# One layer of a hybrid encoder on eight cores: a gate product ahead of the held row additions, and output buffers of their own for the last three tiles

## The chip, the cores and the metric

The kernel runs on the 8 cores of one Trainium2 chip. Each core has a matmul engine (TensorE, "PE" in the profile), VectorE ("DVE"), ScalarE ("ACT"), GpSimd ("POOL") and a sync engine ("SP") that issues most transfers. The cores work independently: each takes half of one batch entry's 4096 rows, and no data passes between cores. The metric is the time on the device of the slowest core in microseconds. Every core executes the same program on data of the same shapes.

## The reference

For each of 4 batch entries with 4096 rows of width 1024:

```
z = rmsnorm(x) @ W_in              # q, k, v, gate_attn, B, C, h_conv, gate_conv
o_A = SubLN(softmax(q1 k1' / 8 + bias) v - lambda * softmax(q2 k2' / 8 + bias) v) * silu(gate_attn)
o_B = B * conv3(C * h_conv) * silu(gate_conv)
x1  = x + concat(o_A, o_B) @ W_out
x2  = x1 + sigmoid(rmsnorm(x1) @ W_g) * (p @ W_p)
out = rmsnorm(x2)
```

Attention has 4 heads with two score matrices each and a bias that falls with the distance. A core computes 2048 rows of `out`, which are 16 tiles of 128 rows (tile 0 to 15), and for them needs the keys and values of all 4096 rows.

## The kernel before, in words

**Stages.** First come the projections. Then a long middle part walks over 429 attention tiles, two per turn: scores on the matmul engine (L961), the exponential on ScalarE (L1453), the product with the values on the matmul engine (L990). Attention is cut into 16 units (head, block of 512 rows), of which the last is number 15, head 1 of rows 1536 to 2047, which belong to tiles 12 to 15. Between the attention tiles the planner places other work: gates, the convolution, and for rows whose units are done the output stage. What isn't placed by then runs in the tail, after the last attention tile.

**The output stage of a tile t** consists of these steps, each for two halves of 512 columns where `half` is in its key:

- `y` (matmul, L859): the product with `W_out`; for tiles 12 to 15 without the chunk of the last unit, so 7 matmuls. `x1` (VectorE, L1353) adds it to the input row. `y_last` (one matmul, L859) and `x1_last` (VectorE, L1360) add the missing chunk.
- `sq3` or `sq3_last` (ScalarE, L1483 for the last four tiles), `eps3` and `rstd3` (GpSimd, L1621 and L1628), `x1n` (VectorE, L1369), and a transposing transfer `x1_t` (sync queue, L1678): the norm of the row and its transpose.
- `pg` (8 matmuls, L1048) and `tanh_pg` (ScalarE, L1477): the gate; `pp` (2 matmuls, L1058) and `gated` (VectorE, L1377): gate times projection.
- `x2` (VectorE, L1383), `sq4` (ScalarE, L1467), `eps4` and `rstd4` (GpSimd), `out` (VectorE, L1389), `store` (sync queue, L1683).

**The end of the last unit.** Its sums are taken out of PSUM (`evac`, VectorE, L1213). Then follow `recip` (L1241), `end_c2`, `end_a`, `end_sum`, `end_sq`, `end_eps` (VectorE, L1245 to L1271), `end_rstd` (GpSimd, L1594), `end_on` (VectorE, L1276), `o_t` (four transposing matmuls, L998), and `mix_a` (VectorE, L1288), which multiplies with the gate and on which every `y_last` waits.

**What sets the order.** A planner in Python writes one list of steps, and each engine executes its own steps of this list in order. Steps wait on semaphores that count the steps of a kind. The list `turns` holds what is still to be placed. In the tail one turn is taken after another, each followed by the steps that are due (`later` gives the delay in turns).

**PSUM banks.** In the tail the eight banks are handed out in a ring. A product waits until the step that empties the bank's previous content is done (`EMPTIED`): a bank of `y` by `x1`, of `pg` by `tanh_pg`.

**Output buffers.** `tanh_pg`, `gated`, `x2` and `out` of a tile work in one buffer of 4 KB per partition, `GP[t % 3]`. So from tile 3 on `tanh_pg` waits until the store of tile t - 3 has landed:

```
            if t >= NGP:
                act.wait_ge(*ld.out(t - NGP))
```

## Time and profile before

| | before |
|---|---|
| three timed runs | 853.28, 853.23 and 852.11 us, median 853.23 us |
| span of the slowest core in the profiled execution (core 7) | 848.8 us |
| spans of the other cores | 845.2 to 848.2 us |
| profiled execution's own time | not listed beside the three; its span is 4.4 us under their median |
| busy share of PE, DVE, ACT, POOL | 91%, 49%, 64%, 28% |
| last attention product on core 7 | about 792 us |

A span runs from the first to the last instruction of a core, and the time of a run is some microseconds longer. All times in rows are microseconds from the span's start. A row of a view in order of time names the engine, the line of the kernel, the operation, the output and inputs by the names of their tensors, and how many instructions it merges. Where the engine was idle before it, the idle time and what ended it stand in brackets. HT, KT, VA, QT, SGA and ZONE are regions of SBUF that several tensors share; psS, psA and psR are the PSUM banks.

### The profile page before, as it was taken

The numbers are of one execution on the slowest core, as the hardware profiler recorded it, in microseconds if no ns is written. First come the engines' busy times: TensorE is split into PE (matmuls) and PEld (weight loads), VectorE is DVE, ScalarE is ACT, GpSimd is POOL, SyncE is SP. The second block draws the span as 40 slices with busy tenths as digits, with TensorE's granted clock in tenths as the row PEclk, the third lists the DMA queues.
The fourth block names the chain that finished last, engine by engine and source line by source line (L and its number), as shares of the span: only waits on it lengthen the run. The fifth ranks groups of instructions, "written<-read, shape, count | busy, mean of one in ns | idle before, by whom it ended". The sixth has DMA issues, their size and how long they took to land.

```text
span 848.8 us, 18039 instructions; the slowest of 8 cores (845.2 to 848.8 us)
## 1 busy us (share of the span) xinstructions
PE 769.4 (91%) x6216; PEld 419.7 (49%) x6216; DVE 414.6 (49%) x680; ACT 543.3 (64%) x677; POOL 236.9 (28%) x336
## 2 busy tenths in 40 slices
PE   1999989999999899999989999899999999999893
PEld 0544435565555455555544455555555555554441
DVE  2953434322336645456458657234343344334677
ACT  2444347786556677677555556787878788887143
POOL 2566632322000322230233451304210413040021
PEclk9999999999999899999999999999999999999997
DMA  8960446421520110031000262511222032151033
GB/s 212 278 186 1 74 112 142 91 57 26 100 52 1 26 26 2 22 110 21 1 2 1 51 94 75 108 25 43 58 76 64 13 76 100 55 133 39 26 75 124
DMA packets 46838, 58.97 MB, mean 69 GB/s; under 512 B 35488, under 2 KB 35616, under 8 KB 45472
## 3 DMA queue, kind: packets, MB, share of 16 engines
q1 hardware_dynamic: 43872, 43.66, 18.4%
q0 software_dynamic: 2880, 14.16, 9.8%
q8 instruction: 54, 0.88, 0.4%
q14 instruction: 32, 0.26, 0.1%
HBM read 55.19 MB, written 8.39 MB: 75 GB/s over the span
## 4 chain that ended last, share of the span: by engine, by line
PE 64%; DVE 10%; issue 8%; ACT 7%; DMA 6%; POOL 3%; SPq 0%; DVEq 0%; ACTq 0%; POOLq 0%
PE psR L854 21%; PE psA L990 15%; PE psS L961 10%; PE psR L859 5%; PE psS L854 5%; ACT ZONE L1453 4%; PE psR L1048 3%; DMA ZONE<-x 2%; DMA WB<-w_in 2%; DMA SGA<-x 2%; DVE ZONE L1213 1%; PE psR L1058 1%; PE psS L957 1%; DMA y<-HT 1%; POOL MIXC L1553 1%
## 5 line engine op out<-in xcount | busy, mean ns | idle before, releaser
L1453 ACT ACTIVATE ZONE<-psS,bias 128x1024 bf16<-128x1024 f32 (+3 forms) x340 | 326.6, 1008 | 103.9 <-PE psS L961 86.5
L990 PE MATMUL psA<-VA,ZONE 128*128 128x129 bf16 x3034 | 219.0, 221 | 7.4 <-DVE ZONE L1213 3.1
L990 PEld LDWEIGHTS psA<-VA,ZONE 128*128 128x128 bf16 x3034 | 191.7, 98 | 64.0 <-issue 20.0
L961 PE MATMUL psS<-QT,KT 64*128 64x512 bf16 (+3 forms) x858 | 133.4, 359 | 12.7 <-ACT ZONE L1453 10.3
L854 PE MATMUL psR<-HT,WB 128*128 128x512 bf16 x536 | 128.0, 382 | 3.8 <-DVE SGA L1288 3.0
L854 PEld LDWEIGHTS psR<-HT,WB 128*128 128x128 bf16 x536 | 47.6, 98 | 74.0 <-issue 26.9
L1453 ACT ACTIVATE ZONE<-psS,bias_own 128x1024 bf16<-128x1024 f32 (+3 forms) x69 | 65.5, 1000 | 21.8 <-PE psS L961 15.7
L961 PEld LDWEIGHTS psS<-QT,KT 64*128 64x128 bf16 x858 | 34.2, 93 | 64.2 <-issue 42.5
L1559 POOL TENSOR_SCALAR c<-rs,neglam 128x4 f32<-128x4 f32 x15 | 6.7, 447 | 200.0 <-DVE rs L1241 200.0
L1621 POOL TENSOR_SCALAR v<-ss 128x1 f32<-128x1 f32 x32 | 7.0, 220 | 174.6 <-ACT QT L1461 66.9
L1553 POOL TENSOR_TENSOR MIXC<-KT 128x512 bf16<-128x512 bf16 x32 | 35.1, 1101 | 55.5 <-ACT KT L1422 55.3
L1048 PE MATMUL psR<-HT 128*128 128x512 bf16 x168 | 43.1, 380 | 1.1 <-DVE HT L1377 0.6
L1402 ACT ACTIVATE ZONE<-ZONE 128x1024 bf16<-128x1024 f32 x24 | 25.3, 1055 | 27.5 <-DMA ZONE<-x 27.4
L1377 DVE SCALAR_TENSOR_TENSOR HT<-HT,psR 128x512 f32<-128x512 f32 x20 | 13.8, 688 | 59.2 <-PE psR L1058 59.2
L1434 ACT ACTIVATE ZONE<-ZONE 128x512 f32<-128x512 f32 x32 | 20.2, 630 | 32.5 <-DVE ZONE L1187 32.5
L1080 DVE SCALAR_TENSOR_TENSOR ZONE<-ZONE,rstd_all 128x1024 bf16<-128x1024 f32 x24 | 31.9, 1337 | 15.2 <-POOL rstd_all L1528 12.8
L1187 DVE COPY ZONE<-psR 128x512 f32<-128x512 f32 x32 | 22.1, 690 | 24.1 <-PE psR L854 23.8
L1353 DVE TENSOR_TENSOR KT<-psR,KT 128x512 f32<-128x512 f32 x16 | 11.1, 691 | 45.5 <-PE psR L859 45.5
L854 PE MATMUL psR<-HT,MIXC 128*128 128x512 bf16 x128 | 30.4, 380 | 0.0
L859 PE MATMUL psR<-KT,SGA 128*128 128x512 bf16 x109 | 28.7, 382 | 1.4 <-issue 0.6
L854 PE MATMUL psR<-MIXC,WB 128*128 128x512 bf16 (+1 forms) x152 | 28.5, 334 | 1.4 <-DMA MIXC<-ZONE 1.0
L859 PE MATMUL psR<-VA,MIXC 128*128 128x512 bf16 x112 | 28.9, 380 | 0.0
(200 smaller groups left out, 1033.7 us busy)
## 6 DMA issues: line engine op xcount, KB each, us to landing
ZONE<-x SPq DMA_DIRECT2D x24, 512.0 KB, 6.0
y<-HT SPq DMA_DIRECT2D x16, 512.0 KB, 2.6
WB<-w_in POOLq DMA_DIRECT2D x6, 1024.0 KB, 10.2
SGA<-x SPq DMA_DIRECT2D x8, 512.0 KB, 15.6
KT<-x SPq DMA_DIRECT2D x8, 512.0 KB, 4.2
VA<-x SPq DMA_DIRECT2D x8, 512.0 KB, 5.3
HT<-w_g POOLq DMA_DIRECT2D x1, 2048.0 KB, 15.0
ZONE<-w_in POOLq DMA_DIRECT2D x1, 1024.0 KB, 10.4
```

Of the source, the lines that this page charges most:

```text
L854: ins = pe.matmul(bank, lhsT=lhs(c), rhs=rhs(c), start=(c == 0), stop=(c == 7))
L859: return pe.matmul(bank, lhsT=lhs, rhs=m.WOUT[c][:, half * 512:(half + 1) * 512], start=start, stop=stop)
L961: ins = pe.matmul(m.psS[b][:, j * 512 + s0 * 128:j * 512 + s1 * 128], lhsT=m.KT[64 * j:64 * j + 64, h, kt * 128:(kt + 1) * 128], rhs=m.QT[ ...
L990: ins = pe.matmul(m.psA[bk][:, col * 129:col * 129 + 129], lhsT=m.ET[e][:, j * 512 + sb * 128:j * 512 + (sb + 1) * 128], rhs=m.VA[:, t["h" ...
L1048: ins = pe.matmul(bank, lhsT=m.X1NT[turn_slot(t)][:, c, :], rhs=m.WG[:, c, cols], start=(c == 0), stop=(c == 7))
L1080: dve.scalar_tensor_tensor(out=m.XN[k % 2], in0=m.XT[row_slot(k)], scalar=m.rstd_all[:, k:k + 1], in1=m.GMIX, op0=ALU.mult, op1=ALU.mult). ...
L1187: dve.tensor_copy(out=m.GRAW[p.raw[kind, key]], in_=m.bank[p.bank[turn, key]]).then_inc(sem[kind], 1)
L1377: dve.scalar_tensor_tensor(out=dst, in0=dst, scalar=1.0, in1=m.bank[p.bank["pp", key]], op0=ALU.add, op1=ALU.mult).then_inc(sem["gated"], 1)
L1402: act.activation(out=m.JUNK, in_=m.XT[row_slot(k)], func=AF.Square, scale=1.0 / 32.0, accum_out=m.ss_all[:, k:k + 1]).then_inc(sem["sq"], 1)
L1434: act.activation(out=m.GTH, in_=m.GRAW[p.raw[raw, key]], func=AF.Tanh, scale=0.5).then_inc(sem[kind], 1)
L1453: act.activation(out=dst.rearrange("p (j q) -> p j q", j=2)[:, :, s0:s1], in_=scores, func=AF.Exp, bias=bias, scale=1.0).then_inc(sem["exp ...
L1553: pool.tensor_tensor(out=m.SQB[square_slot(block, h, j)], in0=dst, in1=dst, op=ALU.mult).then_inc(sem["kq_sq"], 1)
```

## The change

It has three parts.

**Order at the end.** The row additions `x1` of (13, 1), (14, 0), (14, 1), (15, 0) and (15, 1) are held back in a list `late`. The first now stands behind the last unit's `end_rstd`, ahead of `end_on`; the other four stand one by one ahead of the first four `y_last` and `x1_last` pairs, so behind `o_t` and `mix_a`. `pg` (10, 0) with its `tanh_pg` is moved to the place between `mix_a` and the first `y_last`.

**Buffers.** Tiles 13, 14 and 15 get output buffers of their own in ZONE, a region that the attention no longer uses then; `row_home(t)` is 3, 4 and 5 for them. Their `tanh_pg` no longer waits for a store. The sync engine waits for six stores at the end, not for three.

**Signals.** Kinds of steps that nobody waits for (the transfers and "half", the first half of a product that is split around an attention product) no longer have a semaphore, and the 37 half products no longer signal.

```diff
-    turns, waiting, backlog, ended, gone, urgent = [], {}, [], set(), set(), []
+    turns, waiting, backlog, ended, gone, urgent, late = [], {}, [], set(), set(), [], []
...
     def y(t, half):
         p.turn_of("y", (t, half))
-        p.add("x1", (t, half))
+        if p.now >= NT // 2 + 1:
+            late.append((t, half))
+        else:
+            p.add("x1", (t, half))
...
     def y_last(t, half):
+        if late:
+            p.add("x1", late.pop(0))
         p.turn_of("y_last", (t, half))
...
     def close_last(u):
-        urgent.extend((kind, u) for kind in ("end_c2", "end_a", "end_sum", "end_sq", "end_eps", "end_rstd", "end_on"))
+        urgent.extend((kind, u) for kind in ("end_c2", "end_a", "end_sum", "end_sq", "end_eps", "end_rstd"))
...
+    def o_t_last(u):
+        if late:
+            p.add("x1", late.pop(0))
+        p.add("end_on", u)
+        o_t(u)
...
-    turns.append((False, o_t, (LAST,), ("last",)))
+    turns.append((False, o_t_last, (LAST,), ("last",)))
+    turns += output(10)[:1]
     for t in range(12, 16):
         turns += [(False, y_last, (t, half), ("last",)) for half in range(2)]
-    for t in range(10, 16):
+    turns += output(10)[1:]
+    for t in range(11, 16):
         turns += output(t)
...
-        for kind in count:
+        for kind in sorted(count.keys() - TRANSFERS):
...
+        ze, za = Carver(ZONE[:], zone_b), Carver(ZONE[:], zone_b, oacc_at)
+        self.GP += [ze.take([128, D], F32) for _ in range(2)] + [za.take([128, D], F32)]
...
+def row_home(t):
+
+    return t % NGP if t < 13 else t - 13 + NGP
...
-            ins.then_inc(sem[kind], 1)
+            if kind == "pg":
+                ins.then_inc(sem["pg"], 1)
...
-            if t >= NGP:
+            if NGP <= t < 13:
                 act.wait_ge(*ld.out(t - NGP))
-            act.activation(out=m.GP[t % NGP][:, half * 512:(half + 1) * 512], in_=m.bank[p.bank["pg", key]], func=AF.Tanh,
+            elif t == 15:
+                act.wait_ge(*done("o_b", LAST - 1))
+            act.activation(out=m.GP[row_home(t)][:, half * 512:(half + 1) * 512], in_=m.bank[p.bank["pg", key]], func=AF.Tanh,
...
-    for t in range(16 - NGP, 16):
+    for t in range(13 - NGP, 16):
         sp.wait_ge(*ld.out(t))
```

The order on the matmul engine at the end of the last unit. Before, the four transposes of `o_t` (`ident_f`), the eight `y_last` (`KT<-SGA`, one matmul each), then `pg` (10, 0) (L1048) and `pp` (10, 0) (L1058):

```order
L859 MATMUL psS1<-KT,SGA 128x512 x3
L859 MATMUL psS1<-VA,MIXC 128x512 x4
L998 MATMUL psA0<-ident_f,ZONE 128x128 x4
L859 MATMUL psA1<-KT,SGA 128x512
L859 MATMUL psA2<-KT,SGA 128x512
L859 MATMUL psR<-KT,SGA 128x512
L859 MATMUL psS0<-KT,SGA 128x512 x2
L859 MATMUL psS1<-KT,SGA 128x512 x2
L859 MATMUL psA0<-KT,SGA 128x512
L1048 MATMUL psA1<-HT 128x512 x8
L1058 MATMUL psA2<-QT,WB 128x512 x2
```

The same place after, with the line numbers of the changed kernel:

```order
L883 MATMUL psS1<-KT,SGA 128x512 x3
L883 MATMUL psS1<-VA,MIXC 128x512 x4
L1022 MATMUL psA0<-ident_f,ZONE 128x128 x4
L1073 MATMUL psA1<-HT 128x512 x8
L883 MATMUL psA2<-KT,SGA 128x512
L883 MATMUL psR<-KT,SGA 128x512
L883 MATMUL psS0<-KT,SGA 128x512 x2
L883 MATMUL psS1<-KT,SGA 128x512 x2
L883 MATMUL psA0<-KT,SGA 128x512
L883 MATMUL psA1<-KT,SGA 128x512
L1084 MATMUL psA2<-QT,WB 128x512 x2
```

The group of eight has moved from behind the eight `y_last` to the place ahead of them. The banks of the `y_last` are shifted by one.

The order on VectorE at the same place. Before, from `end_eps` (`vsq1`) and `end_on` (`rsd1`) over four `x1` and `mix_a` (`SGA`) to the first four `x1_last` (L1360) and `x1n` (12) (L1369):

```order
L1271 TENSOR_SCALAR vsq1<-ssq1 128x4
L1276 TENSOR_TENSOR ZONE<-ZONE,rsd1 128x512
L1353 TENSOR_TENSOR VA<-psS0,VA 128x512 x2
L1353 TENSOR_TENSOR VA<-psS1,VA 128x512 x2
L1288 SCALAR_TENSOR_TENSOR SGA<-psA0,sublns,SGA 128x512
L1360 TENSOR_TENSOR KT<-psA1,KT 128x512
L1360 TENSOR_TENSOR KT<-psA2,KT 128x512
L1360 TENSOR_TENSOR KT<-psR,KT 128x512
L1360 TENSOR_TENSOR KT<-psS0,KT 128x512
L1369 SCALAR_TENSOR_TENSOR QT<-KT,r3,WB 128x1024
```

After, where L1379 is `x1`, L1386 is `x1_last` and L1395 is `x1n`:

```order
L1297 TENSOR_SCALAR vsq1<-ssq1 128x4
L1379 TENSOR_TENSOR KT<-psR,KT 128x512
L1302 TENSOR_TENSOR ZONE<-ZONE,rsd1 128x512
L1314 SCALAR_TENSOR_TENSOR SGA<-psA0,sublns,SGA 128x512
L1379 TENSOR_TENSOR VA<-psS0,VA 128x512
L1386 TENSOR_TENSOR KT<-psA2,KT 128x512
L1379 TENSOR_TENSOR VA<-psS0,VA 128x512
L1386 TENSOR_TENSOR KT<-psR,KT 128x512
L1379 TENSOR_TENSOR VA<-psS1,VA 128x512
L1386 TENSOR_TENSOR KT<-psS0,KT 128x512
L1379 TENSOR_TENSOR VA<-psS1,VA 128x512
L1386 TENSOR_TENSOR KT<-psS0,KT 128x512
L1395 SCALAR_TENSOR_TENSOR QT<-KT,r3,WB 128x1024
```

`x1` (13, 1), which stood ahead of the reciprocal, now stands ahead of `end_on`, `mix_a` follows `end_on` at once, and the other four `x1` alternate with the first four `x1_last`.

On ScalarE the last seven rows stand in the same order in both: `tanh_pg` (14, 0), `sq4` (13), `tanh_pg` (14, 1), `tanh_pg` (15, 0), `sq4` (14), `tanh_pg` (15, 1), `sq4` (15). Before:

```order
L1477 ACTIVATE HT<-psA1 128x512
L1467 ACTIVATE KT,ss4<-HT 128x1024
L1477 ACTIVATE HT<-psR 128x512
L1477 ACTIVATE HT<-psS0 128x512
L1467 ACTIVATE VA,ss4<-HT 128x1024
L1477 ACTIVATE HT<-psS1 128x512
L1467 ACTIVATE VA,ss4<-HT 128x1024
```

After:

```order
L1505 ACTIVATE ZONE<-psA1 128x512
L1493 ACTIVATE KT,ss4<-ZONE 128x1024
L1505 ACTIVATE ZONE<-psR 128x512
L1505 ACTIVATE ZONE<-psS0 128x512
L1493 ACTIVATE VA,ss4<-ZONE 128x1024
L1505 ACTIVATE ZONE<-psS1 128x512
L1493 ACTIVATE VA,ss4<-ZONE 128x1024
```

No row has moved. The outputs of tiles 13 to 15 are now in ZONE, where they were in HT.

## Rows read from the trace of the kernel before

**Rows 1.** Spans by core: core, span, mean granted clock.

```profile
core 7: 848.8 us, clock 0.983
```

**Rows 2.** Busy time by stretch, core 7: stretch, length, PE, PEld, DVE, ACT, POOL, clock, DMA, GB/s.

```profile
800.00:805.00 5.00, 1.58 (x8) 0.74 (x8) 3.80 (x7) 0.00 (x0) 0.19 (x1) 0.76 0.00 0
835.00:840.00 5.00, 0.00 (x0) 0.00 (x0) 4.72 (x6) 2.77 (x7) 0.76 (x3) 0.67 0.26 105
```

**Rows 3.** Instructions in order of time, VectorE of core 7: start, us, line, operation.

```profile
794.70 0.68 DVE L1353 TENSOR_TENSOR KT<-psR,KT 128x512 f32<-128x512 f32 x1
...
800.29 0.69 DVE L1276 TENSOR_TENSOR ZONE<-ZONE,rsd 128x512 f32<-128x512 f32 x1 [1.26 <-POOL rsd L1594]
800.90 2.48 DVE L1353 TENSOR_TENSOR VA<-psS,VA 128x512 f32<-128x512 f32 x4
803.30 0.74 DVE L1288 SCALAR_TENSOR_TENSOR SGA<-psA,sublns,SGA 128x512 bf16<-128x512 f32 x1
804.94 1.29 DVE L1360 TENSOR_TENSOR KT<-psA,KT 128x512 f32<-128x512 f32 x2 [0.91 <-PE psA L859]
...
808.63 1.28 DVE L1369 SCALAR_TENSOR_TENSOR QT<-KT,r,WB 128x1024 bf16<-128x1024 f32 x1 [1.20 <-POOL r L1628]
809.83 1.28 DVE L1360 TENSOR_TENSOR VA<-psS,VA 128x512 f32<-128x512 f32 x2
...
815.94 1.28 DVE L1369 SCALAR_TENSOR_TENSOR ZONE<-VA,r,WB 128x1024 bf16<-128x1024 f32 x1
```

**Rows 4.** Instructions in order of time, GpSimd of core 7, 799 to 811 us.

```profile
799.18 1.01 POOL L1594 TENSOR_TENSOR rsd<-vsq,mhalf 128x4 f32<-128x4 f32 x1 [11.59 <-DVE vsq L1271]
...
808.83 1.13 POOL L1621 TENSOR_SCALAR v<-ss 128x1 f32<-128x1 f32 x1 [0.32 <-ACT QT L1483]
810.11 0.54 POOL L1628 TENSOR_TENSOR r<-v,mhalf 128x1 f32<-128x1 f32 x1
```

**Rows 5.** Instructions in order of time, matmul engine of core 7, 799 to 811 us.

```profile
799.11 1.03 PE L859 MATMUL psS<-VA,MIXC 128*128 128x512 bf16 x4
801.13 0.63 PE L998 MATMUL psA<-ident_f,ZONE 128*128 128x128 f32 x4 [0.99 <-DVE ZONE L1276]
804.18 1.01 PE L859 MATMUL psA<-KT,SGA 128*128 128x512 bf16 x2 [2.43 <-DVE SGA L1288]
...
807.55 2.83 PE L1048 MATMUL psA<-HT 128*128 128x512 bf16 x8
...
810.64 1.89 PE L1048 MATMUL psR<-HT 128*128 128x512 bf16 x8
```

**Rows 6.** Chain of waits, core 7, 758 to 764 us: start, us, what.

```profile
758.23 0.86 PE psR L1048 x4
759.10 0.46 PE psA L990 x8
...
763.31 0.46 PE psR L998 x4
763.93 0.76 DVE SGA L1288
```

**Rows 7.** Instructions in order of time, core 3, PE and DVE.

```profile
803.76 0.61 PE L859 MATMUL psA<-KT,SGA 128*128 128x512 bf16 x2 [2.42 <-DVE SGA L1288]
...
804.31 1.29 DVE L1360 TENSOR_TENSOR KT<-psA,KT 128x512 f32<-128x512 f32 x2 [0.70 <-PE psA L859]
```

**Rows 8.** Matmul engine of core 3 by stretch: length, busy, clock, DMA, GB/s.

```profile
802.00:804.00 2.00, 0.24 (x2) 1.00 0.00 0
```

**Rows 9.** Instructions in order of time, ScalarE of core 7, at 838 us.

```profile
838.18 0.60 ACT L1477 ACTIVATE HT<-psS 128x512 f32<-128x512 f32 x1 [2.23 <-DMA y<-HT]
```

**Rows 10.** Instructions in order of time, VectorE of core 7, `x2` of tiles 13 to 15.

```profile
833.00 1.23 DVE L1383 SCALAR_TENSOR_TENSOR HT<-HT,KT 128x1024 f32<-128x1024 f32 x1
...
836.84 1.23 DVE L1383 SCALAR_TENSOR_TENSOR HT<-HT,VA 128x1024 f32<-128x1024 f32 x1
...
841.19 1.23 DVE L1383 SCALAR_TENSOR_TENSOR HT<-HT,VA 128x1024 f32<-128x1024 f32 x1
```

More of the change, by code:

```diff
@@ L603, in emptied_scores @@
     return "exp", i
+TRANSFERS = {"load_x", "load_w", "load_gmix", "load_consts", "load_wout", "load_pt", "load_wg", "load_gains", "load_x2", "x_t", "x1_t",
+             "store", "half"}
 class Steps:
@@ L798, in __init__ @@
         self.xt, self.x1t = some("landed_xt", 2), some("landed_x1t", 6)
-        self.w, self.x, self.x2, self.stored = some("landed_w", 4), some("landed_x", NXT), some("landed_x2", NX), some("stored", NGP)
+        self.w, self.x, self.x2, self.stored = some("landed_w", 4), some("landed_x", NXT), some("landed_x2", NX), some("stored", NGP + 3)
     def weights(self, block):
@@ L816, in out @@
     def out(self, t):
-        return self.stored[t % NGP], 16 * (t // NGP + 1)
+        return self.stored[row_home(t)], 16 * (t // NGP + 1 if t < 13 else 1)
 def row_slot(k):
@@ L1031, in tensor_program @@
                 ins = mixed_rows(bank, t, half, c, c == chunks[0], c == chunks[-1])
-            ins.then_inc(sem[kind], 1)
+            if kind == "y":
+                ins.then_inc(sem["y"], 1)
         elif kind == "y_last":
@@ L1048, in tensor_program @@
                 ins = pe.matmul(bank, lhsT=m.X1NT[turn_slot(t)][:, c, :], rhs=m.WG[:, c, cols], start=(c == 0), stop=(c == 7))
-            ins.then_inc(sem[kind], 1)
+            if kind == "pg":
+                ins.then_inc(sem["pg"], 1)
         elif kind == "pp":
@@ L1373, in vector_program @@
             t, half = key
-            dst = m.GP[t % NGP][:, half * 512:(half + 1) * 512]
+            dst = m.GP[row_home(t)][:, half * 512:(half + 1) * 512]
             dve.wait_ge(*done("pp", key))
@@ L1382, in vector_program @@
             dve.wait_ge(*done("gated", (t, 1)))
-            dve.scalar_tensor_tensor(out=m.GP[t % NGP], in0=m.GP[t % NGP], scalar=0.5, in1=m.X[out_slot(t)], op0=ALU.mult,
+            dve.scalar_tensor_tensor(out=m.GP[row_home(t)], in0=m.GP[row_home(t)], scalar=0.5, in1=m.X[out_slot(t)], op0=ALU.mult,
                                      op1=ALU.add).then_inc(sem["x2"], 1)
@@ L1388, in vector_program @@
             dve.wait_ge(*done("rstd4", t))
-            dve.scalar_tensor_tensor(out=m.GP[t % NGP], in0=m.GP[t % NGP], scalar=m.r4[:, t:t + 1], in1=m.GFIN, op0=ALU.mult,
+            dve.scalar_tensor_tensor(out=m.GP[row_home(t)], in0=m.GP[row_home(t)], scalar=m.r4[:, t:t + 1], in1=m.GFIN, op0=ALU.mult,
                                      op1=ALU.mult).then_inc(sem["out"], 1)
@@ L1466, in scalar_program @@
             act.wait_ge(*done("x2", t))
-            act.activation(out=m.X[out_slot(t)].bitcast(BF16)[:, 0:D], in_=m.GP[t % NGP], func=AF.Square, scale=1.0 / 32.0,
+            act.activation(out=m.X[out_slot(t)].bitcast(BF16)[:, 0:D], in_=m.GP[row_home(t)], func=AF.Square, scale=1.0 / 32.0,
                            accum_out=m.ss4[:, t:t + 1]).then_inc(sem[kind], 1)
@@ L1682, in sync_program @@
             sp.wait_ge(*done("out", t))
-            sp.dma_start(out=m.y_d[t * 128:(t + 1) * 128, :], in_=m.GP[t % NGP]).then_inc(ld.stored[t % NGP], 16)
-    for t in range(16 - NGP, 16):
+            sp.dma_start(out=m.y_d[t * 128:(t + 1) * 128, :], in_=m.GP[row_home(t)]).then_inc(ld.stored[row_home(t)], 16)
+    for t in range(13 - NGP, 16):
         sp.wait_ge(*ld.out(t))
```

## The prediction

> **What bounds the kernel now.** I read the spans by core first, then the busy time by stretch, the instructions of each engine in order of time, and the chain of waits. The slowest core is core 7 with 848.8 us [rows 1]; the three timed runs have a median of 853.23 us, so 4.4 us lie around the span, and I leave them as they are. Up to 790 us nothing is reordered. In what follows the matmul engine is nearly idle between 800 and 805 us (1.58 us busy of 5) and no longer works from 835 to 840 us, where VectorE is busy for 4.72 us of 5 [rows 2]. So the tail is a chain through VectorE, ScalarE and GpSimd, and a matmul counts only where VectorE waits for it.
>
> The tail has two parts. In the first (794.7 to 816 us) the last attention unit is normalized, turned by the matmul engine (`o_t`), gated (`mix_a`), and its share added to rows 12 to 15 (`x1_last`). In the second, one tile of output after another is finished: `x2` on VectorE, a square on ScalarE, two small steps on GpSimd, `out` on VectorE, a store.
>
> **The change, part by part, on core 7.**
>
> *One row addition leaves the chain in front of the reciprocal.* `x1` (13, 1) stands there at 794.70 us. Four such additions begin at 800.90 us and what is behind them at 803.30 us, so one takes 2.40 / 4 = 0.60 us [rows 3]. It now stands behind `end_eps`, where VectorE idles for 1.26 us until GpSimd's power (799.18 us, 1.01 us) is done [rows 3, 4]. An addition of 0.60 us fits. Gain 0.60 us: `end_on` begins at 799.69 us and not at 800.29 us. The bounds are 0 (GpSimd slowed by the addition beside it) and 0.60 us. GpSimd's short power takes 0.54 us at 810.11 us beside VectorE's additions of the same form (809.83 us on); another GpSimd step takes 1.13 us beside `x1n` (808.63 us on), which has both its inputs in SBUF [rows 3, 4]. The addition has one input in PSUM, so I take no slowing and 0.60 us.
> The Trainium skill's page "Perfetto Trace Analysis" (section "Optimizing Scalar/DVE Operations") reminds its reader that the two engines share an SBUF read port, so spreading work over both may not help; taken alone it would put the 0.60 us back. Its page "SBUF — State Buffer" (section "Who interferes with whom") narrows this to VectorE instructions with two SBUF inputs or in the two-port modes; by that rule, with which the two GpSimd rows agree, the gain stays.
>
> *`mix_a` no longer stands behind four row additions.* The turning begins 801.13 - 800.29 = 0.84 us after `end_on` [rows 3, 5], so now at 799.69 + 0.84 = 800.53 us. The last row product of the matmul engine (799.11 us, 1.03 us long) ends at 800.14 us and does not hold it back [rows 5]. In the middle of the kernel `mix_a` begins 763.93 - 763.31 = 0.62 us after the turning [rows 6]. So here it begins at 801.15 us, 2.15 us before its 803.30 us.
>
> *The matmuls of the last unit stand behind the first gate product of tile 10, `pg` (10, 0).* From `mix_a` to the first of them it is 804.18 - 803.30 = 0.88 us [rows 3, 5], so they could begin at 802.03 us. Ahead of them now stand the eight matmuls of `pg` (10, 0), from about 801.1 us (the turning takes 0.63 us). Eight of this kind take 1.89 us (810.64 us), the end of the last lying some 0.16 us beside what follows; this very group took 2.83 us in before, mostly at the lowered clock (807.55 us) [rows 5]. These are my bounds, 1.73 and 2.7 us, and I take 1.73 us, since the engine now idles for only 0.4 us ahead of the turning. The matmuls of the last unit then begin at 802.85 us. On core 3, whose clock stayed at 1.00, VectorE's first `x1_last` begins 804.31 - 803.76 = 0.55 us behind the matmul's start [rows 7, 8]; core 7 had 804.94 - 804.18 = 0.76 us at the lowered clock. So `x1_last` begins at 803.4 us instead of 804.94 us. The filled gap isn't free: without it this would be 802.03 + 0.55 = 802.6 us.
>
> *The held additions stand between the first `x1_last`.* The first of the four is done while VectorE waits for the matmuls. The step to look at is `x1n` (12), which in before begins 808.63 - 804.94 = 3.69 us after the first `x1_last` [rows 3]. The way goes over the second `x1_last` (0.60 us later) and 3.09 us from there through ScalarE's square and GpSimd's two steps. Now the second is two places later: 1.20 + 3.09 = 4.29 us. VectorE's own seven operations up to there take 7 x 0.60 = 4.20 us, so it has no pause and the way sets it. `x1n` (12) begins at 803.4 + 4.3 = 807.7 us, 0.93 us earlier. Behind it VectorE's order is the old one, and the same squares and steps follow each `x1_last`, so 0.93 us goes through to `x1n` (15), before at 815.94 us [rows 3]. The `tanh` of tile 10 that is out of ScalarE's and VectorE's way by then adds between 0 and 0.1 us; I take 0.05 us.
>
> *Own buffers for tiles 13 to 15.* One wait for a store is seen: ScalarE idles for 2.23 us until the store of tile 12 has landed, and begins the `tanh` of tile 15 at 838.18 us [rows 9]. `x2` of tile 14 comes 836.84 - 833.00 = 3.84 us after that of tile 13, but `x2` of tile 15 comes 841.19 - 836.84 = 4.35 us after tile 14 [rows 10]. Without the wait the pace of 3.84 us is left, at which VectorE has hardly a pause: gain 0.51 us, with 0 as the other bound, if something else is late there.
>
> *Signals and waits taken or added.* 37 half groups on the matmul engine no longer signal. Such a group of four is followed by the next after 759.10 - 758.23 = 0.87 us [rows 6], where 4 x 1.73 / 8 = 0.865 us is the pace without signals: at most 5 ns each, 0.2 us in all; I take nothing. The three waits added for stores at the end of the sync queue are passed before the last store lands.
>
> **Sum.** 0.93 + 0.05 + 0.51 = 1.49 us on core 7, whose span would be 847.3 us. It has 0.2 us of this only because its clock had fallen; a core like 3 gains 1.28 us. Which core is slowest changes from run to run, so I take 1.4 us: 853.23 - 1.4 = 851.8 us.
>
> **Rivals.** A measurement of this kernel can tell about 0.2%, 1.7 us, from no change, and the sum is below that.
>
> *A, more than forecast (851.1 us).* If a signal holds up the following matmul by 20 ns, 37 of them in front of a bound matmul engine give 0.7 us. For it: the engine sets the pace there. Against it: the 0.87 us above.
> The Trainium skill's page "TensorE: Matmul & The Clock Gate" (section "The cost: per-tile semaphore tail") gives about 26 ns per increment for tiles that signal together; by that figure, an estimate, it would be 1.0 us. The row above does not agree for signals that stand apart.
>
> *B, the wait for the store hides another (852.3 us).* If `x2` of tile 15 keeps its 4.35 us, 0.51 us is missing. For it: ScalarE has a square and two `tanh` to do in the same place. Against it: at tile 14, where no store is waited for, the same work fits into 3.84 us.
>
> *C, GpSimd slowed beside the moved addition (852.4 us).* 0.60 us is missing; the two GpSimd rows speak against it.
>
> *D, slower than before: the clock falls ahead of `pg` (10, 0) (853.6 us and more).* Core 7's granted clock fell within 800 to 805 us (0.76 in the mean), behind idle time of the matmul engine; core 3's did not [rows 2, 8]. At 1.2 GHz the eight matmuls take 2 x 1.73 = 3.46 us: `x1_last` would begin at 801.1 + 3.46 + 0.76 = 805.3 us, `x1n` (12) at 809.6 us, 1.0 us later than before; with the 0.56 us won behind it the sum is +0.4 us. The change loses from the point where `pg` (10, 0) takes over 3.1 us (`x1n` (12) at 808.63 + 0.56 = 809.2 us, less 4.3 us, less 0.7 us, less 801.1 us). Against it: the idle time of 0.99 us before the turning and of 2.43 us behind it [rows 5] shrinks to 0.4 us. A later fall, among the spread out matmuls of the last unit, costs nothing at first: the second gate product of tile 10 began at 810.64 us, and VectorE wants it behind `x1n` (15) at 815.94 us [rows 3, 5].
>
> **How the numbers follow.** Forecast 0.62, A 0.12, B 0.10, C 0.06, D 0.06, anything else 0.04. The three runs before lie between 852.11 and 853.28 us, so a median has a noise of about 0.5 us; with it and the bounds above the forecast's own cases reach from 850.9 to 852.7 us. With most of A below, and B, C and the mildest of D above, the range is 850.4 to 853.4 us. Faster by over 0.2% means under 851.5 us: most of A and the lower third of the forecast, 0.36. Slower by over 0.2% means over 854.9 us: a D that lasts, or the rest, 0.05. Within 0.2%: 0.59.
>
> **What would show it.** Right: `mix_a` about 1.5 us behind `end_on`, not 3.0; the first `x1_last` 2.2 us behind `mix_a`; `x1n` (12) 4.3 us behind that; `x2` of tile 15 3.84 us behind tile 14, and no wait of ScalarE for a store. Wrong: `pg` (10, 0) over 3 us; GpSimd's power over 1.1 us; a new pause of VectorE ahead of the `x1_last` of tiles 14 and 15, whose matmuls wait until the held additions have emptied their banks; or a difference that arises before 790 us.

## The result: faster by 0.2%, at the edge of what can be told

| | before | after |
|---|---|---|
| median time, 11 runs each in turn on one chip | 852.49 us (852.11 to 854.01) | 850.68 us (849.93 to 852.07) |
| ratio of the times, 95% interval | | 0.9977 (0.9969 to 0.9986) |
| median time of the same pair once more, on another occasion | 851.91 us (27 runs) | 850.89 us (9 runs), ratio 0.9987 (0.9976 to 0.9999) |
| mean of the eight cores' spans on that occasion | 848.12 us | 846.95 us |
| the same mean on the first occasion | not recorded | 846.87 us (11 runs) |
| slowest core of the profiled execution | core 7, 848.8 us | core 1, 851.0 us |
| the tail: from the start of the last group of `evac` to the end of the span | 55.92 to 56.01 us, core 7 56.20 us | 54.77 to 54.82 us on all cores |

The forecast was 851.8 us with a range of 850.4 to 853.4 us, and the time is 850.68 us. All medians, ratios and means here and below leave out the runs in which one die was disturbed. The profiled execution of after is no typical one: its slowest core is longer than that of before although its tail is shorter (the last section says what sets its die 0 apart). So I compare distances within the tail, and not the moments. Within one kernel they agree between cores to about 0.02 us, but for one step on core 7 of before, whose clock had fallen.

The slowest core of after, with its span and its mean granted clock:

```profile
core 1: 851.0 us, clock 0.981
```

VectorE of core 1 after, in order of time (start, us, line, operation, idle time before it and what ended it). L1379 is `x1`, L1302 `end_on`, L1314 `mix_a`, L1386 `x1_last`, L1395 `x1n`, L1409 `x2`:

```profile
796.22 2.16 DVE L1239 SCALAR_TENSOR_TENSOR ZONE<-psA,fAB,ZONE 128x129 f32<-128x129 f32 x8 [0.34 <-PE psA L1014]
798.49 0.20 DVE L1267 RECIPROCAL rs<-ZONE 128x8 f32<-128x8 f32 x1
...
802.17 0.69 DVE L1379 TENSOR_TENSOR KT<-psR,KT 128x512 f32<-128x512 f32 x1
803.49 0.69 DVE L1302 TENSOR_TENSOR ZONE<-ZONE,rsd 128x512 f32<-128x512 f32 x1 [0.63 <-POOL rsd L1622]
805.14 0.75 DVE L1314 SCALAR_TENSOR_TENSOR SGA<-psA,sublns,SGA 128x512 bf16<-128x512 f32 x1 [0.96 <-PE psA L1022]
...
807.08 0.69 DVE L1386 TENSOR_TENSOR KT<-psA,KT 128x512 f32<-128x512 f32 x1 [0.58 <-PE psA L883]
...
811.36 1.28 DVE L1395 SCALAR_TENSOR_TENSOR QT<-KT,r,WB 128x1024 bf16<-128x1024 f32 x1
...
818.62 1.28 DVE L1395 SCALAR_TENSOR_TENSOR ZONE<-VA,r,WB 128x1024 bf16<-128x1024 f32 x1 [0.52 <-POOL r L1656]
...
820.61 1.23 DVE L1409 SCALAR_TENSOR_TENSOR HT<-HT,VA 128x1024 f32<-128x1024 f32 x1
...
824.23 1.28 DVE L1415 SCALAR_TENSOR_TENSOR HT<-HT,r,WB 128x1024 f32<-128x1024 f32 x1 [1.80 <-POOL r L1656]
...
826.22 1.23 DVE L1409 SCALAR_TENSOR_TENSOR HT<-HT,VA 128x1024 f32<-128x1024 f32 x1
...
831.83 1.23 DVE L1409 SCALAR_TENSOR_TENSOR HT<-HT,KT 128x1024 f32<-128x1024 f32 x1
...
835.68 1.23 DVE L1409 SCALAR_TENSOR_TENSOR ZONE<-ZONE,KT 128x1024 f32<-128x1024 f32 x1
...
839.52 1.23 DVE L1409 SCALAR_TENSOR_TENSOR ZONE<-ZONE,VA 128x1024 f32<-128x1024 f32 x1
...
843.37 1.23 DVE L1409 SCALAR_TENSOR_TENSOR ZONE<-ZONE,VA 128x1024 f32<-128x1024 f32 x1
```

GpSimd of the same core, with `end_rstd` (L1622) and `eps3` of tile 13 (L1649), and then its matmul engine, with `o_t` (L1022), `pg` (L1073) and the first `y_last` (L883):

```profile
802.38 1.01 POOL L1622 TENSOR_TENSOR rsd<-vsq,mhalf 128x4 f32<-128x4 f32 x1 [11.19 <-DVE vsq L1297]
812.75 0.19 POOL L1649 TENSOR_SCALAR v<-ss 128x1 f32<-128x1 f32 x1 [1.51 <-ACT QT L1511]
```

```profile
804.33 0.63 PE L1022 MATMUL psA<-ident_f,ZONE 128*128 128x128 f32 x4 [0.59 <-DVE ZONE L1302]
804.79 1.89 PE L1073 MATMUL psA<-HT 128*128 128x512 bf16 x8
806.52 0.38 PE L883 MATMUL psA<-KT,SGA 128*128 128x512 bf16 x1
...
820.96 2.28 PE L1073 MATMUL psR<-HT,ZONE 128*128 128x512 bf16 x8
...
826.04 1.89 PE L1073 MATMUL psS<-HT,ZONE 128*128 128x512 bf16 x8
```

Five distances carry the result, each beside its counterpart in [rows 3, 4, 5, 10]. `end_on` to `mix_a` is 805.14 - 803.49 = 1.65 us (before 3.01 us). `mix_a` to the first `x1_last` is 1.94 us (before 1.64 us on core 7, 1.44 us on the others). From there to `x1n` (12) it is 4.28 us (before 3.69 us), and to `x1n` (15) 7.26 us more (before 7.31 us). `x2` of tiles 12 to 15 follow each other in 3.85 us, and no 4.35 us is left. The gap is filled. The turning, the four transposes of `o_t`, begins 3.20 us later on this core (804.33 us) than on core 7 of before (801.13 us), so the stretch that corresponds to 800 to 805 us there is 803.2 to 808.2 us here. The matmul engine is busy for 3.54 us of it at a clock of 1.00, where it had 1.58 us at 0.76 [rows 2]. By stretch, with the columns of [rows 2]:

```profile
803.20:808.20 5.00, 3.54 (x18) 1.51 (x16) 3.17 (x5) 0.60 (x1) 0.19 (x1) 1.00 0.01 3
...
820.00:824.00 4.00, 4.00 (x17) 1.65 (x16) 2.32 (x3) 2.07 (x4) 0.61 (x2) 0.81 0.34 67
```

### The profile page after: what moved, and what is told of

The parts are those of the page before. It is cut to its first block, busy times and chain, and to the rows that moved or that the text cites. A ratio compares the mean times of both kernels' runs of the same rounds, so it can differ in the third digit from the quotient of the medians.

```text
span 851.0 us, 18038 instructions; the slowest of 8 cores (844.3 to 851.0 us)
## 1 busy us (share of the span) xinstructions
PE 772.9 (91%) x6216; PEld 421.0 (49%) x6216; DVE 414.6 (49%) x680; ACT 543.8 (64%) x677; POOL 236.4 (28%) x336
## 4 chain that ended last, share of the span: by engine, by line
PE 70%; DVE 10%; issue 8%; ACT 6%; DMA 3%; POOL 2%; DVEq 0%; ACTq 0%; SPq 0%; POOLq 0%
PE psR L878 23%; PE psA L1014 16%; PE psS L985 10%; PE psS L878 7%; PE psR L883 5%; ACT ZONE L1479 4%; PE psR L1073 3%; DMA WB<-w_in 2%; DVE ZONE L1239 1%; PE psR L1084 1%; DMA ZONE<-x 1%; PE psS L981 1%; PE psS L991 1%; PE psA L900 1%; DVE SGA L1314 1%
## 5 line engine op out<-in xcount | busy, mean ns | idle before, releaser
L1649 POOL TENSOR_SCALAR v<-ss 128x1 f32<-128x1 f32 x32 | 6.1, 190 | 175.2 <-ACT QT L1487 67.5
L1073 PE MATMUL psR<-HT 128*128 128x512 bf16 x168 | 43.1, 380 | 1.1 <-DVE HT L1403 0.6
L1379 DVE TENSOR_TENSOR KT<-psR,KT 128x512 f32<-128x512 f32 x16 | 11.1, 692 | 45.5 <-PE psR L883 45.5
L1122 DVE CAST VA<-psR 128x384 bf16<-128x384 f32 (+2 forms) x19 | 11.3, 592 | 39.9 <-PE psR L878 39.9
L883 PE MATMUL psR<-KT,SGA 128*128 128x512 bf16 x109 | 28.4, 380 | 1.2 <-DVE HT L1403 0.3
```

Source lines behind the costliest of these rows:

```text
L883: return pe.matmul(bank, lhsT=lhs, rhs=m.WOUT[c][:, half * 512:(half + 1) * 512], start=start, stop=stop)
L1073: ins = pe.matmul(bank, lhsT=m.X1NT[turn_slot(t)][:, c, :], rhs=m.WG[:, c, cols], start=(c == 0), stop=(c == 7))
```

## The experiments

The theories under test: the gain comes from the reciprocal's chain, from `mix_a` and from the buffers; the gate product in the gap, called the fill below, costs something (forecast 0.8 us); and the signals bring nothing. The rivals named a gain by the signals (A), a wait that only moves (B), a slowed GpSimd (C) and a fallen clock (D).

### The same kernel again

The first comparison gave 1.8 us between the medians, more than the sum of the steps. So the pair ran again, with no edit.

> The changed kernel once more, as the yardstick for the others. Theory T (the tail alone gives the gain): from VectorE's first step on the last unit's sums to the end of the span 54.8 us on every core, where before has 55.9 to 56.2 us, and 1.4 us less time than before (about 0.16%). Theory S (the signals that are gone give the rest): 1.9 us less, the same as in the first comparison.

Measured: 850.89 us against 851.91 us, ratio 0.9987 (0.9976 to 0.9999). Its tail is 54.78 to 54.81 us on seven cores and 54.90 us on core 6, as the first time. Between the first and the second comparison the gain of medians goes from 1.8 to 1.0 us while the tail doesn't move. The mean of the cores' spans, which depends less on one core, is 848.12 us before and 846.95 us after in this comparison: 1.2 us. The tail is shorter by the same 1.2 us (1.4 us on core 7). What follows is that the change gives 1.2 us. The rest of the first comparison's 1.8 us lies ahead of the tail, where the last group of `evac` begins anywhere between 788.6 and 798.2 us, from one core and execution to the next.

### Only the signals

```diff
-        for kind in count:
+        for kind in sorted(count.keys() - TRANSFERS):
...
-            ins.then_inc(sem[kind], 1)
+            if kind == "pg":
+                ins.then_inc(sem["pg"], 1)
```

These edits (with the list of those kinds, `TRANSFERS`, and the same edit for `y`) were put on the kernel before.

> The kernel before with only the signals of the half products and the unused semaphores removed. Theory T: no change, within 0.05%, and a tail of 55.9 to 56.2 us. Theory S: 0.5 us or more faster, and the whole of it before the last attention tile.

Measured: 851.94 us against 851.91 us, ratio 1.0002 (0.9990 to 1.0013), mean span 848.02 us against 848.12 us. The tail is 55.96 to 56.30 us, that of before within 0.1 us. Rival A finds nothing for it: its 0.7 us would be 0.9992, which lies just within the interval of the ratio. The mean span moved by 0.1 us only, and from the spread of the runs' mean spans this difference is uncertain by some 0.4 us, an estimate, so 0.7 us is unlikely. The page "TensorE: Matmul & The Clock Gate" of the Trainium skill (section "The cost: per-tile semaphore tail") has about 26 ns per increment where every tile of a packed group signals; 37 of them would be 1.0 us by that figure, an estimate, or a ratio of 0.9989. That lies just outside the interval.

The three new buffers each take a semaphore for their stores, and the signals part gives back those of the kinds that nobody waits for. Whether the buffers would work without it is not shown: that version was not run.

### Without the gate product in the gap

```diff
     turns.append((False, o_t_last, (LAST,), ("last",)))
-    turns += output(10)[:1]
     for t in range(12, 16):
         turns += [(False, y_last, (t, half), ("last",)) for half in range(2)]
-    turns += output(10)[1:]
-    for t in range(11, 16):
+    for t in range(10, 16):
         turns += output(t)
```

> The changed kernel without the gate product in the gap: pg (10, 0) stands behind the eight matmuls of the last unit again, the held additions and the buffers stay. Theory T: these matmuls start when mix_a is done, 0.88 us after it begins, and the first x1_last comes 0.5 us earlier (3.1 us after end_on instead of 3.6 us), x1n (12) too, and the tail is 0.4 to 0.5 us shorter than that of the changed kernel: 54.35 us. Rival K (the gap has to be filled so that the clock stays up): the matmul engine falls to half clock in it, and the first x1_last comes no earlier, the tail is 54.8 us or longer.

Measured: 849.40 us, ratio 0.9978 (0.9965 to 0.9992). The tail is 54.34 to 54.45 us, 0.4 us shorter than with the product, on all cores. VectorE of its slowest core, 3 (L1300 `end_on`, L1312 `mix_a`, L1384 `x1_last`), and its matmul engine by stretch (length, busy, granted clock, DMA share, GB/s):

```profile
801.23 0.69 DVE L1300 TENSOR_TENSOR ZONE<-ZONE,rsd 128x512 f32<-128x512 f32 x1 [0.63 <-POOL rsd L1620]
802.88 0.75 DVE L1312 SCALAR_TENSOR_TENSOR SGA<-psA,sublns,SGA 128x512 bf16<-128x512 f32 x1 [0.96 <-PE psA L1020]
...
804.33 0.69 DVE L1384 TENSOR_TENSOR KT<-psA,KT 128x512 f32<-128x512 f32 x1
...
808.61 1.28 DVE L1393 SCALAR_TENSOR_TENSOR QT<-KT,r,WB 128x1024 bf16<-128x1024 f32 x1
```

```profile
804.00:806.00 2.00, 1.06 (x5) 0.98 0.02 4
806.00:808.00 2.00, 1.02 (x2) 0.50 0.00 0
```

The first `x1_last` comes 1.45 us behind `mix_a` without a pause, where it was 1.94 us. So the product in the gap costs 0.49 us in this kernel, and not the 0.8 us that I had put down. Without it the granted clock drops to 0.50, the 1.2 GHz level, at about 806 us here. It does so on every core, beginning between 800 and 806 us, for 3.4 to 6.8 us. With the fill it did so on three of the eight cores in the first profile of after and on two in the second, and later. In this kernel the lowered clock costs nothing, as the matmul engine is still ahead of VectorE.

### One addition, the fill alone, a doubled fill, no buffers

The next four kernels have one profiled execution each. A single time says nothing at this size; their traces say where each piece starts. The first is the kernel before with `x1` (13, 1) alone behind `end_rstd`:

```diff
-        p.add("x1", (t, half))
+        if (t, half) != (13, 1):
+            p.add("x1", (t, half))
...
-        urgent.extend((kind, u) for kind in ("end_c2", "end_a", "end_sum", "end_sq", "end_eps", "end_rstd", "end_on"))
+        urgent.extend((kind, u) for kind in ("end_c2", "end_a", "end_sum", "end_sq", "end_eps", "end_rstd"))
+        urgent.extend([("x1", (13, 1)), ("end_on", u)])
```

> The kernel before with one edit: x1 (13, 1) stands ahead of end_on and not ahead of the reciprocal. Theory H (the addition had covered 0.19 us in which the reciprocal would have waited for the last evac anyway): end_on comes 0.40 us earlier against the first evac (7.27 us, not 7.67 us), all behind it has its old distances, the tail is 0.4 us shorter, 55.5 to 55.8 us. Rival C (GpSimd's power is slowed beside it): GpSimd's instruction takes over 1.01 us, or starts later behind end_eps than in before.

```profile
793.40 2.16 DVE L1215 SCALAR_TENSOR_TENSOR ZONE<-psA,fAB,ZONE 128x129 f32<-128x129 f32 x8 [0.35 <-PE psA L992]
795.66 0.20 DVE L1243 RECIPROCAL rs<-ZONE 128x8 f32<-128x8 f32 x1
...
799.34 0.69 DVE L1355 TENSOR_TENSOR KT<-psR,KT 128x512 f32<-128x512 f32 x1
800.67 0.69 DVE L1278 TENSOR_TENSOR ZONE<-ZONE,rsd 128x512 f32<-128x512 f32 x1 [0.63 <-POOL rsd L1596]
```

These are `evac`, `recip`, the addition and `end_on`. `evac` to `end_on` takes 7.27 us, before 7.67 us: the gain is 0.40 us and not 0.60 us, and the tail is 55.51 to 55.79 us. The missing 0.20 us is at the reciprocal. It begins 795.66 - 793.40 = 2.26 us behind the start of `evac`. On the other cores it is 2.26 or 2.27 us. In the kernel before the addition began 2.08 us behind it and the reciprocal 0.60 us later:

```profile
792.62 2.16 DVE L1213 SCALAR_TENSOR_TENSOR ZONE<-psA,fAB,ZONE 128x129 f32<-128x129 f32 x8 [0.35 <-PE psA L990]
794.70 0.68 DVE L1353 TENSOR_TENSOR KT<-psR,KT 128x512 f32<-128x512 f32 x1
795.30 0.19 DVE L1241 RECIPROCAL rs<-ZONE 128x8 f32<-128x8 f32 x1
```

The last of the eight `evac` instructions lets the addition begin at 794.70 us. The addition, which reads something else, starts 2.08 us behind the start of `evac`; the reciprocal in its place starts only 2.26 to 2.27 us behind it. The likely reason is that it reads what `evac` writes and waits for its semaphore. The addition covered this 0.19 us. Rival C falls in the same stretch: GpSimd's power takes 1.01 us beside the addition, as it did with VectorE idle in [rows 3, 4]:

```profile
799.55 1.01 POOL L1596 TENSOR_TENSOR rsd<-vsq,mhalf 128x4 f32<-128x4 f32 x1 [11.19 <-DVE vsq L1273]
```

The Trainium skill's page "SBUF — State Buffer" (section "Who interferes with whom") states that a VectorE instruction with at most one SBUF input, outside the two-port modes, does not contend with GpSimd. The 1.01 us agrees.

The second is the kernel before with `pg` (10, 0) in the gap and nothing else:

```diff
+    turns += output(10)[:1]
     for t in range(12, 16):
...
-    for t in range(10, 16):
+    turns += output(10)[1:]
+    for t in range(11, 16):
```

> The kernel before with one edit: pg (10, 0) and its tanh stand between mix_a and the first matmul of the last unit. Theory T: they fit into the 2.4 us in which the matmul engine waited for mix_a, so mix_a comes 3.00 us behind end_on as in before, the first x1_last 1.44 us behind it on every core (before had 1.65 us on the core whose clock had fallen), and the tail is that of before or up to 0.2 us shorter. Rival (the filled gap was the gain): the first x1_last comes over 0.5 us earlier.

Measured: the distances are those of before on a core with its clock up (7.67, 3.00, 1.44, 3.68 us), and the tail is 55.86 to 56.11 us. By itself the fill gives nothing but the 0.05 us of the early `tanh` and the 0.2 us of a core whose clock would have fallen. It costs nothing either, as four additions of VectorE lie beside it.

The third has both gate products of tile 10 in the gap:

```diff
-    turns += output(10)[:1]
+    turns += [output(10)[0], output(10)[2]]
     for t in range(12, 16):
         turns += [(False, y_last, (t, half), ("last",)) for half in range(2)]
-    turns += output(10)[1:]
+    turns += [output(10)[1], output(10)[3]]
```

> The changed kernel with both gate products of tile 10 ahead of the matmuls of the last unit, 16 matmuls and not 8. Theory T: each eight there beyond what mix_a takes puts the chain back by their 1.73 us, so the first x1_last comes 3.66 us behind mix_a and not 1.93 us, and the tail is 1.7 us longer than that of the changed kernel, 56.5 us. Rival (VectorE's held additions take the room): under 1 us longer.

```profile
806.64 0.69 DVE L1386 TENSOR_TENSOR KT<-psR,KT 128x512 f32<-128x512 f32 x1 [2.31 <-PE psR L883]
...
817.59 0.68 DVE L1403 SCALAR_TENSOR_TENSOR HT<-HT,psS 128x512 f32<-128x512 f32 x1
818.20 1.28 DVE L1395 SCALAR_TENSOR_TENSOR ZONE<-VA,r,WB 128x1024 bf16<-128x1024 f32 x1
```

Here the wait for the matmuls is 2.31 us, and the first `x1_last` comes 3.65 us behind `mix_a` (802.99 us), 1.7 us more than in after: one more product costs its own length. Yet the tail is only 0.95 us longer, at 55.72 to 55.93 us, where 56.5 us were expected. The other 0.79 us comes back because `gated` (10, 1) (the row of 817.59 us) is now placed ahead of `x1n` (15), where VectorE had waited 0.52 us for GpSimd in after (the row of 818.62 us), and `x2` of tile 10 follows 1.20 us behind `x1n` (15) instead of 1.99 us. The expectation had not seen this. So a product moved forward pays back at its consumer, if that fits into a pause.

Two products in the gap did not keep the clock up: it was at 0.50 on all eight cores for 3.4 to 6.8 us, beginning between 806 and 810.5 us, without a cost. With the one product of the second kernel it fell on no core there.

The fourth is after with the three old buffers:

```diff
 def row_home(t):
 
-    return t % NGP if t < 13 else t - 13 + NGP
+    return t % NGP
...
-            if NGP <= t < 13:
+            if t >= NGP:
                 act.wait_ge(*ld.out(t - NGP))
-            elif t == 15:
-                act.wait_ge(*done("o_b", LAST - 1))
...
-    for t in range(13 - NGP, 16):
+    for t in range(16 - NGP, 16):
         sp.wait_ge(*ld.out(t))
```

> The changed kernel with the three shared output buffers of before. Theory T: ScalarE waits for the store of tile 12 again, x2 of tile 15 comes 4.3 to 4.4 us behind that of tile 14 and not 3.85 us, the steps before it keep their distances, and the tail is 0.5 us longer, 55.3 us. Rival B: no difference.

```profile
841.09 0.60 ACT L1503 ACTIVATE HT<-psS 128x512 f32<-128x512 f32 x1 [2.22 <-DMA y<-HT]
```

The wait for the store is back (2.22 us of ScalarE, as in [rows 9]), `x2` of tile 15 comes 4.34 to 4.45 us behind that of tile 14, and the tail is 55.28 to 55.39 us, 0.5 us longer. The buffers are worth their 0.50 us, and rival B falls.

### A better version: `out` of tiles 10 and 11 later

The rows of after show `x2` of tiles 10, 11 and 12 at 5.61 us from each other, the later ones at 3.85 us. Between the first ones VectorE waits 1.80 us for GpSimd ahead of an `out` (the row of 824.23 us; the next is the same). Tiles from 12 on have their `out` five turns later, tiles 10 and 11 only two.

```diff
-            p.later(2 if t < 12 else 5, ("out", t), ("store", t))
+            p.later(2 if t < 10 else 5, ("out", t), ("store", t))
```

> The changed kernel with out and store of tiles 10 and 11 placed five turns later and not two, as those of tiles 12 to 15 are. Theory T (the last output tiles are bound by a loop over VectorE, ScalarE and GpSimd, in which out waits for the square of its own tile and holds up the gated product of the next): x2 of tiles 11 and 12 come 3.85 us after the one before and not 5.61 us, the tail is 3.5 us shorter (51.3 us), the time about 847.2 us. Rival P (the matmul engine with 4.3 us per tile becomes the bound): the steps are 4.3 us apart towards the end, and the tail is only 1.5 to 2.5 us shorter.

Measured: 847.07 us, ratio 0.9934 (0.9915 to 0.9954), and 848.80 us, ratio 0.9959 (0.9943 to 0.9974), in a repetition. `x2` of its slowest core, 6:

```profile
819.96 1.23 DVE L1409 SCALAR_TENSOR_TENSOR HT<-HT,VA 128x1024 f32<-128x1024 f32 x1
...
823.80 1.23 DVE L1409 SCALAR_TENSOR_TENSOR HT<-HT,VA 128x1024 f32<-128x1024 f32 x1
...
827.65 1.23 DVE L1409 SCALAR_TENSOR_TENSOR HT<-HT,KT 128x1024 f32<-128x1024 f32 x1
```

All steps are 3.84 or 3.85 us, and the tail is 51.23 to 51.41 us on all cores, 3.5 us shorter (2 x 1.76). The repetition has the same tail, 51.26 to 51.44 us:

> The kernel with out of tiles 10 and 11 placed later and pg (10, 0) in front, once more, as the yardstick on the same chip: tail 51.3 us on every core, time 4.7 us under that of before.

Its mean span is 844.05 us where the first had 842.93 us. The tail repeats to 0.1 us and the time does not; what differs lies ahead of it. Against the kernel before, the tail is 4.7 us shorter; the two ratios stand for 5.6 and 3.5 us, around that.

Does the fill pay once the steps are this short?

```diff
-            p.later(2 if t < 12 else 5, ("out", t), ("store", t))
+            p.later(2 if t < 10 else 5, ("out", t), ("store", t))
...
     turns.append((False, o_t_last, (LAST,), ("last",)))
-    turns += output(10)[:1]
     for t in range(12, 16):
         turns += [(False, y_last, (t, half), ("last",)) for half in range(2)]
-    turns += output(10)[1:]
-    for t in range(11, 16):
+    for t in range(10, 16):
         turns += output(t)
```

> Both edits on the changed kernel that shortened its tail: out of tiles 10 and 11 five turns later, and pg (10, 0) behind the matmuls of the last unit. Theory T: they act at different places and add, the tail is 50.85 us (54.79 less 3.5 and less 0.43), the time 5.1 us under that of before. Rival P (the matmul engine, which now starts its products 0.4 us to 1.7 us later against VectorE's steps, becomes the bound): x2 of tiles 14 and 15 are over 3.85 us apart, and the tail is 51.2 us or more.

Measured: 847.52 us, ratio 0.9954 (0.9940 to 0.9969). The cores part. On cores 2, 6 and 7 the tail is 50.82 to 50.92 us, the 0.4 us better that the fill costs. On core 1 it is 51.40 us, and on cores 0, 3, 4 and 5 it is 52.05 to 52.62 us. The clock fell to 0.50 on all eight, for 3.4 us on the first four and for 6.8 us on the last four. Core 3, the matmul engine and VectorE (L1401 `gated`, L1407 `x2`):

```profile
809.64 3.62 PE L1071 MATMUL psA<-HT 128*128 128x512 bf16 x8
```

```profile
835.11 1.23 DVE L1407 SCALAR_TENSOR_TENSOR ZONE<-ZONE,VA 128x1024 f32<-128x1024 f32 x1
...
838.69 0.69 DVE L1401 SCALAR_TENSOR_TENSOR ZONE<-ZONE,psA 128x512 f32<-128x512 f32 x1 [0.56 <-ACT ZONE L1503]
839.49 1.23 DVE L1407 SCALAR_TENSOR_TENSOR ZONE<-ZONE,VA 128x1024 f32<-128x1024 f32 x1
```

```profile
808.00:810.00 2.00, 1.18 (x4) 0.46 (x4) 2.00 (x3) 0.76 (x2) 0.73 (x2) 0.50 0.00 0
810.00:812.00 2.00, 2.00 (x6) 0.76 (x5) 2.00 (x4) 0.67 (x3) 0.73 (x2) 0.50 0.14 30
```

`pg` (10, 0) takes 3.62 us at a clock of 0.50. From 810 us on the matmul engine has no pause, and VectorE now waits 0.56 us ahead of the second `gated` of the last tile, so that `x2` comes 839.49 - 835.11 = 4.38 us behind the one before. The low clock alone does not do this. In the version with late `out` and the fill in front, core 1 was at 0.50 for as long:

```profile
808.00:810.00 2.00, 2.00 (x6) 0.73 (x5) 2.00 (x4) 0.77 (x2) 0.73 (x2) 0.50 0.00 0
810.00:812.00 2.00, 2.00 (x6) 0.73 (x5) 2.00 (x4) 1.15 (x2) 0.43 (x2) 0.50 0.68 131
```

Its tail is 51.32 us like that of its neighbours. There `pg` (10, 0) was already done. So the fill gives two things: a lead of one product, 1.7 us, for the matmul engine, and a clock that falls on fewer cores (four of eight in that version, two in its repetition, all eight without the fill). The 1.2 to 1.8 us are lost where the lead is missing and the clock is down for 6.8 us. How much of it each would cost by itself was not separated.

The last version puts the product behind the first two `y_last`, where it holds up no addition:

```diff
-            p.later(2, ("x1n", t), ("x1_t", t))
+            p.later(3 if t == 12 else 2, ("x1n", t), ("x1_t", t))
...
-            p.later(2 if t < 12 else 5, ("out", t), ("store", t))
+            p.later(2 if t < 10 else 5, ("out", t), ("store", t))
...
-    turns += output(10)[:1]
     for t in range(12, 16):
         turns += [(False, y_last, (t, half), ("last",)) for half in range(2)]
+        if t == 12:
+            turns += output(10)[:1]
```

> The kernel with out of tiles 10 and 11 placed later, and pg (10, 0) behind the first two matmuls of the last unit, where the matmul engine waits for banks that VectorE's held additions empty; VectorE's order is unchanged. Theory T (a product ahead of the first of these matmuls costs the chain 0.48 us, one left for later costs the matmul engine's lead; in its waits between them it costs neither): first x1_last 1.45 us behind mix_a, x2 of all tiles 3.85 us apart on every core, tail 50.85 us, 0.43 us under that with the product in front. Rival: the lead is lost all the same because the clock falls, x2 over 4.2 us apart on some cores, tail 51.5 us or more there.

Its slowest core, 7, matmul engine (L1074 `pg`) and VectorE (L1315 `mix_a`, L1387 `x1_last`):

```profile
804.74 1.89 PE L1074 MATMUL psR<-HT 128*128 128x512 bf16 x8
```

```profile
803.29 0.75 DVE L1315 SCALAR_TENSOR_TENSOR SGA<-psA,sublns,SGA 128x512 bf16<-128x512 f32 x1 [0.96 <-PE psA L1023]
...
804.74 0.69 DVE L1387 TENSOR_TENSOR KT<-psA,KT 128x512 f32<-128x512 f32 x1
```

Measured: 846.20 us (4 runs) against 852.37 us, ratio 0.9932 (0.9914 to 0.9950). The first `x1_last` is 1.45 us behind `mix_a`, `pg` (10, 0) takes 1.89 us, the clock fell on no core there in this one profile, and the tail is 50.77 to 50.99 us on all. It has both halves: the place without cost, and the clock with the lead. Between this version and the one with the fill ahead, 0.4 us lies in the tail; their times overlap.

## Why the prediction was right, and where it was not

The time lies in the range and its direction is the forecast's, and the place of each gain was right. Two terms were off in size, and one distance was misread. The time being in the range says little by itself: the range of 850.4 to 853.4 us would also have held no change at all, as the kernel before has 852.49 us. What bears the account out is the distances in the tail. The forecast gave 0.59 to a change within 0.2% and 0.36 to a larger gain; the first comparison has 0.23%, the repetition 0.13%.

*One addition leaves the chain of the reciprocal: forecast 0.60 us, measured 0.40 us.* This term was mis-sized. I counted the length of the instruction that goes, and not when its successor could start in its place: the reciprocal waits 2.27 us from the start of `evac`, and 0.19 us of the addition's 0.60 us lay within that wait. The chosen bound, no slowing of GpSimd, was right (1.01 us).

*`mix_a`: forecast 0.84 + 0.62 = 1.46 us behind `end_on`, measured 1.65 us.* The 0.84 us is right (804.33 - 803.49). The 0.62 us was misread. In [rows 6] the chain of waits has the turning from 763.31 us, where the piece before it in the chain ends, while its first transpose had begun beside that piece:

```profile
763.15 0.61 PE L998 MATMUL psR<-ident_f,ZONE 128*128 128x128 f32 x4
```

763.93 - 763.15 = 0.78 us is the distance from the group's start, and after has 805.14 - 804.33 = 0.81 us. It cost nothing, because the product in the gap is what the `y_last` wait for.

*`pg` (10, 0) ahead: forecast 1.73 us at the full clock, measured 806.52 - 804.79 = 1.73 us.* Right, and D did not come: the clock was 1.00. The matmuls of the last unit begin 2.19 us behind the turning's start, where I had 2.32 us, as the product starts beside the last transpose. The first `x1_last` is 3.59 us behind `end_on` instead of 3.71 us, which gives back 0.12 us of the 0.20 us lost at the reciprocal. Only the cost of the fill was too high, 0.8 us for 0.49 us. Its two ends moved towards each other: with the fill `x1_last` came 0.12 us earlier, and without it, 1.45 us behind `mix_a`, it comes later with `mix_a` by 0.19 us.

*`x1n` (12): forecast 4.29 us, measured 4.28 us.* Right, with no pause of VectorE between. *The early `tanh`: forecast 0.05 us, measured 7.31 - 7.26 = 0.05 us.* *Buffers: forecast 0.51 us, measured 0.50 us*, again by its removal. *Signals: forecast nothing, measured 1.0002.*

*The sum: forecast 1.28 us for a core with its clock up, 1.49 us for core 7.* The tails show 1.1 to 1.2 us and 1.4 us. The two errors of 0.20 and 0.12 us have opposite signs and partly cancel, which is luck, and the rest is rounding. The forecast time lay 1.1 us over the measured one. Of this 0.7 us is in what it started from: the median of the kernel before is 853.23 us in three runs and 852.49 us in eleven. The other 0.4 us is what the first comparison shows over 1.4 us, and nothing in the tail carries it. Whether it is more than spread stays open; the repetition, with 1.0 us between the medians, speaks for spread.

The rivals: B is refuted by the 3.85 us at tile 15, C by GpSimd's 1.01 us and D by the 1.89 us of `pg` (10, 0). For A nothing is seen (1.0002 with the signals alone), though the interval does not quite exclude its 0.7 us. D's mechanism exists, though. The clock of cores 2, 3 and 4 fell later in after, between 803 and 814 us, as the prediction had allowed, without a cost. In the version with late `out` and no fill, where the matmul engine also lacks its lead, four cores lose 1.2 to 1.8 us.

## What to carry to other kernels

An instruction that leaves a chain can give back less than its length if it stood behind a producer: its successor, which depends on that producer, may have had to wait for part of that time anyway (0.19 us of 0.60 us here). Read the distance from one group to the next from the groups' starts in order of time, not from a chain of waits, which shows a group only from where the piece before it ends. Work moved into an idle gap of a side engine has a price at the place (0.49 us here, nothing two matmuls later) and a use that shows only once the other engine is faster. And look at the pace of the repeated steps first: here two rows of 5.61 us among rows of 3.85 us were worth 3.5 us, three times the whole change.

## What the runs showed of the hardware that was not expected

The granted clock has a value between its two levels. On the cores of die 0 it was about 0.81 for 5.5 to 6.9 us from some 820 us on in after, while the matmul engine was busy without a pause: its 4 us of 4, at 0.81, stand in the row of 820.00 us. The gate product of 820.96 us takes 2.28 us, 1.21 times the 1.89 us of the one at 826.04 us, which fits 1 / 0.81 = 1.23. It cost nothing there, as VectorE was behind. The same trace has three to five such stretches more on each core of die 0, the first from about 32 us on, and none on die 1. In all eleven runs of after in the first comparison die 0 has the lower mean clock (0.981 to 0.983 against 0.986 to 0.991) and spans that are 2.4 to 4.9 us longer in the mean of its cores. In the profile of the repetition no core has a stretch at 0.81. So the 846.87 us of the first occasion is a mean over two unlike dies, and that it comes close to the 846.95 us of the second is partly chance; why one die was held back there is open.

The small GpSimd step `eps3` of tile 13 took 1.13 us beside `x1n` (12) in before [rows 3, 4] and 0.19 us in after (the row of 812.75 us), where it begins as `x1n` (12) ends (811.36 us, 1.28 us long). That is the same neighbourhood effect that the prediction named, seen from its other side.
